# Contiguous copies of dilated queries, a chunked finalize with fewer buffers, and one additional matmul per batch, in a hybrid attention layer

**Profiler page.** The page is one execution under the profiler, slowest core; times in us unless marked ns, Lnnn a source line. Parts: engine busy times, 40 slices in busy tenths (PEclk is TensorE's granted clock), DMA queues, the critical chain, the costliest instruction groups (busy, mean ns, idle before and its releaser), DMA issues. The chain is left out here.

```text
span 1510.8 us, 19100 instructions; the slowest of 8 cores (1492.0 to 1510.8 us)
## 1 busy us (share of the span) xinstructions
PE 1144.5 (76%) x5456; PEld 552.4 (37%) x5456; DVE 860.7 (57%) x1113; ACT 749.0 (50%) x1106; POOL 256.5 (17%) x190
## 2 busy tenths in 40 slices
PE   2787878787878797258654999499499949945987
PEld 1333424333434343134322554245245424522433
DVE  1727372828273643177777666766676676762322
ACT  3838484847566673275566443644644364450000
POOL 2403140404131331021122000200200020020000
PEclk9989989999999999555555555555555555557999
DMA  9953222231313212855453602240260120006998
GB/s 207 168 131 105 95 94 103 97 130 68 131 68 121 78 52 91 222 151 154 122 167 92 188 1 60 77 143 29 60 191 1 56 83 1 1 0 235 301 307 298
DMA packets 134950, 176.72 MB, mean 117 GB/s; under 512 B 8128, under 2 KB 110528, under 8 KB 130752
## 3 DMA queue, kind: packets, MB, share of 16 engines
q1 hardware_dynamic: 125376, 158.21, 33.4%
q0 software_dynamic: 9472, 17.30, 5.7%
HBM read 124.63 MB, written 59.77 MB: 122 GB/s over the span
## 5 line engine op out<-in xcount | busy, mean ns | idle before, releaser
L621 ACT ACTIVATE Pb<-st_ps 128x1024 bf16<-128x1024 f32 x256 | 260.3, 1023 | 335.6 <-PE st_ps L607 244.6
L631 PE MATMUL ot_ps<-Pb,Vt 128*128 128x256 bf16 (+1 forms) x1280 | 262.8, 372 | 154.4 <-DVE Pb L623 135.6
L607 PE MATMUL st_ps<-QTc,KTc 64*128 64x256 bf16 (+1 forms) x1344 | 330.1, 403 | 22.0 <-DMA KTc<-KTs 22.0
L341 PE MATMUL pj_ps<-xsT,w 128*128 128x512 bf16 x1344 | 321.4, 388 | 12.6 <-DVE ta L369 7.8
L623 DVE TENSOR_TENSOR Pb<-Pb,mask_sb 128x1024 bf16<-128x1024 bf16 x256 | 176.0, 692 | 192.8 <-ACT Pb L621 192.5
L631 PEld LDWEIGHTS ot_ps<-Pb,Vt 128*128 128x128 bf16 x1280 | 138.6, 135 | 285.3 <-issue 253.2
L374 POOL TENSOR_TENSOR tc<-ta,tb 128x512 f32<-128x512 f32 x104 | 156.2, 1502 | 414.2 <-DVE tb L372 414.2
L607 PEld LDWEIGHTS st_ps<-QTc,KTc 64*128 64x128 bf16 x1344 | 151.4, 135 | 162.9 <-issue 115.5
L676 POOL TENSOR_TENSOR Rt<-Rt,Gc 128x512 f32<-128x512 f32 x64 | 85.6, 1337 | 657.5 <-ACT Rt L674 657.5
L341 PEld LDWEIGHTS pj_ps<-xsT,w 128*128 128x128 bf16 x1344 | 130.9, 100 | 172.9 <-issue 37.8
L369 DVE SCALAR_TENSOR_TENSOR ta<-pj_ps,gv,cosb 128x512 f32<-128x512 f32 x104 | 77.3, 743 | 142.4 <-PE pj_ps L341 142.3
(11 more groups left out here) (41 smaller groups left out, 848.8 us busy)
## 6 DMA issues: line engine op xcount, KB each, us to landing
xt<-x SPq DMA_DIRECT2D x32, 512.0 KB, 5.8
Vt<-Vs SPq DMA_DIRECT2D x8, 2048.0 KB, 16.2
x<-x SPq DMA_DIRECT2D x32, 512.0 KB, 11.7
out<-o SPq DMA_DIRECT2D x32, 512.0 KB, 11.0
Vs<-vst SPq DMA_DIRECT2D x32, 384.0 KB, 2.5
QTs<-o SPq DMA_DIRECT2D x64, 128.0 KB, 1.8
GTs<-g SPq DMA_DIRECT2D x64, 128.0 KB, 2.0
QTc<-QTs SPq DMA_DIRECT2D x8, 1024.0 KB, 5.7
```

The costliest lines, as they stand in the source:

```text
L341: op(PE, lambda e, pslot=pslot, dc=dc, bs=bs: e.matmul(pj_ps[pslot][:], lhsT=w16[:, dc, col0:col0 + 128], rhs=xsT[bs][:, dc, :], start=(dc ...
L607: op(PE, lambda e: e.matmul(st_ps[stb][:, 128 * pos:128 * pos + n], lhsT=KTc[sl][p0:p0 + 64, tok(kunit)], rhs=QTc[sl][p0:p0 + 64, qsl], st ...
L621: op(ACT, lambda e: e.activation(out=Pb[pb][:], in_=st_ps[stb][:], func=AF.Exp), reads=[r_st[stb]], writes=[r_Pb[pb]])
L631: op(PE, lambda e: e.matmul(ot_ps[ob][:, col:col + n], lhsT=Vt[vs_][:, vunit, 128 * hl:128 * hl + 128], rhs=Pb[pb][:, 128 * pos:128 * pos ...
```

**Starting point.**

| what | value |
|---|---|
| median of 3 executions | 1509.21 us (1508.76 to 1511.2) |
| profiled execution | 1512.31 us; span of its slowest core 1510.8 us, all cores 1492.0 to 1510.8 |
| busy over the span | PE 76%, DVE 57%, ACT 50%, POOL 17% |
| stage 1, to about 606 us | granted clock 0.96 to 1.00 at its end |
| stage 2, windows 632 to 850 and 850 to 1372 us | granted clock 0.51 and 0.50 |
| stage 3, window 1372 to 1511 us | granted clock 0.92 |
| ScalarE exponent of one batch, L621 | 1023 ns, x256 |
| VectorE mask of one batch, L623 | 692 ns, x256 |
| VectorE accumulate: plain copy L660, strided add L663 | 683 ns, 1059 ns |
| one finalize (pair 5) | TensorE's last scores of the next pair begin at 1074.36 us; GpSimd's first multiply at 1077.30; VectorE's masks go on at 1097.29 |

**Task.**

```python
def reference(x, norm_gain, w_in, q_norm_a, k_norm_a, sinks_a, q_norm_b, k_norm_b, w_out):
    ...
        hdn = rmsnorm(x, norm_gain[i])
        proj = jnp.einsum("bsd,de->bse", hdn, w_in[i])
        q_a, k_a, v_a, g_a, q_b, k_b, v_b, g_b = jnp.split(proj, split_at, axis=-1)
        q_a = rope(rmsnorm(...)); k_a = rope(rmsnorm(...))      # 8 heads, 2 key/value heads
        o_a, _, _ = banded_attention(q_a, k_a, v_a, A_WINDOW - 1, sinks=sinks_a[i])
        o_a = o_a.reshape(b, S, A_WIDTH).astype(x.dtype) * jax.nn.silu(g_a)
        q_b = rope(rmsnorm(...)); k_b = rope(rmsnorm(...))      # 8 heads
        o_b = dilated_attention(q_b, k_b, v_b)   # patterns (128,1), (512,4), (2048,16)
        o_b = o_b.reshape(b, S, B_WIDTH).astype(x.dtype) * jax.nn.silu(g_b)
        x = x + jnp.einsum("bse,ed->bsd", jnp.concatenate([o_a, o_b], axis=-1), w_out[i])
```

**Change tried.** Four things change in stage 2. (1) For dilations 4 and 16, GpSimd copies the queries of a pair, in four parts, to a buffer in which each residue class is contiguous; the score matmuls read from it. The copies for the next pair are issued behind the last batch of the same dilation. Keys are still read with the stride. (2) Each batch has one more matmul, 128x128 weights by 512 columns, of mask data into a PSUM bank of its own that nobody reads. (3) To make room, the score buffers fall from three to two, and finalize's `Rt` and `Mx` from eight blocks to two. (4) Finalize stores each block of 512 tokens by itself, eight GpSimd DMAs of 128 KB instead of one of 1 MB.

```diff
--- before.py
+++ after.py
@@ -501,13 +501,18 @@
                 NV = 4
                 Vt = [sb2(f"Vt{i}", [128, 32, 256], BF16) for i in range(NV)]
                 acc = [sb2(f"acc{i}", [128, S], F32) for i in range(2)]
-                Rt = sb2("Rt", [128, S], F32)
-                Mx = sb2("Mx", [128, S], BF16)
+                Rt = sb2("Rt", [128, 2, 512], F32)
+                Mx = sb2("Mx", [128, 2, 512], BF16)
+                QTf = {4: sb2("QTf4", [128, S], BF16), 16: sb2("QTf16", [128, S], BF16)}
+                r_QTf = {4: Res("QTf4"), 16: Res("QTf16")}
                 NP = 4
                 Pb = [sb2(f"Pb{i}", [128, 1024], BF16) for i in range(NP)]
-                NSTB = 3
+                NSTB = 2
                 st_ps = [ps2(f"st_ps{i}", [128, 1024], F32) for i in range(NSTB)]
                 ot_ps = [ps2(f"ot_ps{i}", [128, 512], F32) for i in range(2)]
+                dm_ps = ps2("dm_ps", [128, 512], F32)
+                r_dm = Res("dm")
+                NFILL = 1
 
                 R = lambda n: Res(n)
                 r_mask, r_sinkb, r_lmask = R("mask"), R("sinkb"), R("lmask")
@@ -517,7 +522,7 @@
                 r_Vt = [R(f"Vt{i}") for i in range(NV)]
                 r_acc = [R(f"acc{i}") for i in range(2)]
                 r_Rt = R("Rt")
-                r_Mx = R("Mx")
+                r_Mx = [R("Mx0"), R("Mx1")]
                 r_Pb = [R(f"Pb{i}") for i in range(NP)]
                 r_st = [R(f"st{i}") for i in range(NSTB)]
                 r_ot = [R(f"ot{i}") for i in range(2)]
@@ -526,7 +531,7 @@
                 d_k = [sch.dma_sem(f"d_k{i}") for i in range(2)]
                 d_g = [sch.dma_sem(f"d_g{i}") for i in range(2)]
                 d_v = [sch.dma_sem(f"d_v{i}") for i in range(NV)]
-                d_mx = sch.dma_sem("d_mx")
+                d_mx = [sch.dma_sem(f"d_mx{i}") for i in range(2)]
 
                 op(SP, lambda e: e.dma_start(out=mask_sb[:], in_=masks.rearrange("m p f -> p m f")),
                    writes=[r_mask], dsem=d_c2)
@@ -603,21 +608,34 @@
                         start = r + dil * 128 * b
                         return slice(start, start + dil * 255 + 1, dil)
 
-                    def qk(kunit, qsl, pos, n, first):
+                    def qk(kunit, qunit, pos, n, first):
+                        if dil == 1:
+                            start = 128 * qunit
+                            rhs = QTc[sl][p0:p0 + 64, start:start + n]
+                            rq = r_QTc[sl]
+                        else:
+                            r, b = qunit // nb, qunit % nb
+                            start = r * (S // dil) + 128 * b
+                            rhs = QTf[dil][p0:p0 + 64, start:start + n]
+                            rq = r_QTf[dil]
                         op(PE, lambda e: e.matmul(
                             st_ps[stb][:, 128 * pos:128 * pos + n], lhsT=KTc[sl][p0:p0 + 64, tok(kunit)],
-                            rhs=QTc[sl][p0:p0 + 64, qsl], start=True, stop=True),
-                           reads=[r_KTc[sl], r_QTc[sl]], writes=[r_st[stb]], partial=not first)
+                            rhs=rhs, start=True, stop=True),
+                           reads=[r_KTc[sl], rq], writes=[r_st[stb]], partial=not first)
 
                     u0 = units[0]
-                    qk(u0 if u0 == 0 else u0 - 1, tok(u0), 7, 128, True)
+                    qk(u0 if u0 == 0 else u0 - 1, u0, 7, 128, True)
                     for i in range(3):
                         if not firsts[i + 1]:
-                            qk(units[i], tok2(units[i]), 2 * i, 256, False)
+                            qk(units[i], units[i], 2 * i, 256, False)
                         else:
-                            qk(units[i], tok(units[i]), 2 * i, 128, False)
-                            qk(units[i], tok(units[i + 1]), 2 * i + 1, 128, False)
-                    qk(units[3], tok(units[3]), 6, 128, False)
+                            qk(units[i], units[i], 2 * i, 128, False)
+                            qk(units[i], units[i + 1], 2 * i + 1, 128, False)
+                    qk(units[3], units[3], 6, 128, False)
+                    for _ in range(NFILL):
+                        op(PE, lambda e: e.matmul(dm_ps[:], lhsT=mask_sb[:, 0, 0:128], rhs=mask_sb[:, 1, 0:512],
+                                                  start=True, stop=True),
+                           reads=[r_mask], writes=[r_dm])
                     op(ACT, lambda e: e.activation(out=Pb[pb][:], in_=st_ps[stb][:], func=AF.Exp),
                        reads=[r_st[stb]], writes=[r_Pb[pb]])
                     op(DVE, lambda e: e.tensor_tensor(out=Pb[pb][:], in0=Pb[pb][:], in1=mask_sb[:, mi, :], op=ALU.mult),
@@ -666,26 +684,42 @@
                 def finalize(c, sl):
                     for j in range(NBLK):
                         cs_ = slice(512 * j, 512 * j + 512)
+                        jb = j % 2
                         ra0, ra1 = r_accb[0][j], r_accb[1][j]
-                        op(ACT, lambda e, cs_=cs_: e.activation(out=Rt[0:64, cs_], in_=acc[0][64:128, cs_], func=AF.Ln),
-                           reads=[ra0], writes=[r_Rtb[j]])
-                        op(ACT, lambda e, cs_=cs_: e.activation(out=Rt[64:128, cs_], in_=acc[1][0:64, cs_], func=AF.Ln),
-                           reads=[ra1], writes=[r_Rtb[j]], partial=True)
-                        op(ACT, lambda e, cs_=cs_: e.activation(out=Rt[:, cs_], in_=Rt[:, cs_], func=AF.Exp, scale=-1.0),
-                           reads=[], writes=[r_Rtb[j]])
-                        op(POOL, lambda e, cs_=cs_: e.tensor_tensor(out=Rt[:, cs_], in0=Rt[:, cs_], in1=Gc[sl][:, cs_],
-                                                                    op=ALU.mult),
-                           reads=[r_Gc[sl]], writes=[r_Rtb[j]])
-                        op(DVE, lambda e, cs_=cs_: e.tensor_tensor(out=Mx[0:64, cs_], in0=acc[0][0:64, cs_],
-                                                                   in1=Rt[0:64, cs_], op=ALU.mult),
-                           reads=[ra0, r_Rtb[j]], writes=[r_Mx], partial=(j > 0))
-                        op(DVE, lambda e, cs_=cs_: e.tensor_tensor(out=Mx[64:128, cs_], in0=acc[1][64:128, cs_],
-                                                                   in1=Rt[64:128, cs_], op=ALU.mult),
-                           reads=[ra1, r_Rtb[j]], writes=[r_Mx], partial=True)
-                    op(POOL, lambda e: e.dma_start(out=MTs[c], in_=Mx[:]), reads=[r_Mx], writes=[r_MTs[c]],
-                       dsem=d_mx)
-
-                r_Rtb = [Res(f"Rt{j}") for j in range(NBLK)]
+                        rR = r_Rtb[jb]
+                        op(ACT, lambda e, cs_=cs_, jb=jb: e.activation(out=Rt[0:64, jb, :], in_=acc[0][64:128, cs_],
+                                                                       func=AF.Ln),
+                           reads=[ra0], writes=[rR])
+                        op(ACT, lambda e, cs_=cs_, jb=jb: e.activation(out=Rt[64:128, jb, :], in_=acc[1][0:64, cs_],
+                                                                       func=AF.Ln),
+                           reads=[ra1], writes=[rR], partial=True)
+                        op(ACT, lambda e, jb=jb: e.activation(out=Rt[:, jb, :], in_=Rt[:, jb, :], func=AF.Exp, scale=-1.0),
+                           reads=[], writes=[rR])
+                        op(POOL, lambda e, cs_=cs_, jb=jb: e.tensor_tensor(out=Rt[:, jb, :], in0=Rt[:, jb, :],
+                                                                           in1=Gc[sl][:, cs_], op=ALU.mult),
+                           reads=[r_Gc[sl]], writes=[rR])
+                        op(DVE, lambda e, cs_=cs_, jb=jb: e.tensor_tensor(out=Mx[0:64, jb, :], in0=acc[0][0:64, cs_],
+                                                                          in1=Rt[0:64, jb, :], op=ALU.mult),
+                           reads=[ra0, rR], writes=[r_Mx[jb]])
+                        op(DVE, lambda e, cs_=cs_, jb=jb: e.tensor_tensor(out=Mx[64:128, jb, :], in0=acc[1][64:128, cs_],
+                                                                          in1=Rt[64:128, jb, :], op=ALU.mult),
+                           reads=[ra1, rR], writes=[r_Mx[jb]], partial=True)
+                        op(POOL, lambda e, cs_=cs_, jb=jb: e.dma_start(out=MTs[c][:, cs_], in_=Mx[:, jb, :]),
+                           reads=[r_Mx[jb]], writes=[r_MTs[c]], dsem=d_mx[jb], partial=(j > 0))
+
+                def deinterleave(c, dil):
+                    sl = c % 2
+                    L = S // dil
+                    src = QTc[sl][:].rearrange("p (i r) -> p r i", r=dil)
+                    dst = QTf[dil][:].rearrange("p (r i) -> p r i", r=dil)
+                    nparts = 4
+                    rr = dil // nparts
+                    for q in range(nparts):
+                        op(POOL, lambda e, q=q: e.tensor_copy(out=dst[:, q * rr:(q + 1) * rr, :],
```

(10 more changed lines are left out.)

**Outcome.** Run time went down by 2.0%.

| | before | changed kernel |
|---|---|---|
| median of ten executions each | 1511.1 us | 1481.6 us |
| ratio, with 95% interval | 1 | 0.9801 (0.9769 to 0.9832) |

The account below looks back on a forecast made before the run. The prediction took TensorE to bound the attention loop, at a granted clock of 0.50. Loops -132 us, finalize +64, copies +10 and last store -5 gave about -60 us: 1450 us predicted, range 1385 to 1600.

Parts of the forecast that it names:

- The clock rises: Attention loop, TensorE: the filler was expected to raise the granted clock from 0.50, cutting TensorE to about 1.3 us per batch.
- The sign itself: Attention before the change: the clock's one rise, reading 0.93, came when ten value matmuls followed each other without a gap.
- The reason given for it: Attention loop: the filler uses all 128 rows and lengthens TensorE's dense stretches, so the clock should rise; no separate size.
- The size of the loop gain: Attention batches: 1.55 us without dilation and 1.85 with it, VectorE then bounding; -51 and -81, in sum -132 us.
- the step that failed: Finalize: GpSimd's store in each block waits for VectorE's products, making a serial chain; +8 us per pair, +64 us.
- The old block: Finalize before the change: one block was put at about 2.5 us.
- The new block: Finalize after the change: one block as a serial chain with handovers was put at about 3.5 us.
- Contiguous queries: Attention, dilation 16: scores fall from 2.10 to 1.1 us per batch, 64 us less over 64 batches.
- The copies on GpSimd: GpSimd: the dilation-16 query copies stand ahead of finalize, costing about +10 us.
- Two score buffers instead of three: Attention loop: fewer score buffers cost little, as ScalarE needs 1.02 us per batch.
- The last store: End of finalize: the last store is smaller, saving 5 us.

**Why the prediction was right in its direction and wrong in its size.**

**The main cause.** The change speeds up the attention loops by 129 us and takes 94 us of that back in finalize; 30 us remain of 1511. The loops gain because a dummy matmul of 512 columns and 128 rows per batch brings TensorE's clock from 1.2 to 2.4 GHz for 324 us of attention (3 us before), and because contiguous queries shorten the scores of dilation 16 from 2.10 to 0.69 us (1.07 at the low clock). Finalize loses because GpSimd issues a store in each of its eight blocks, and its in-order stream then waits for VectorE before the next multiply. Built up in three steps: cutting the store alone takes the old kernel from 1511.1 to 1596.6 us; adding contiguous queries, with the smaller buffers that make room for them, gives 1543.7; adding the filler gives 1481.6. That is +85, -53 and -62 us; as ratios to the kernel before they are 1.059, 1.0226 and 0.9801, with intervals that lie apart.

**The clock rises: right.** The prediction read the 0.93 in the window where ten value matmuls followed each other as a sign that the filler would raise the clock. It does: with the filler the granted clock is 1.00 in most of the inner part of each dilated pair, without it 0.50 throughout, and the kernel without it takes 1543.7 us. The sign itself was weak, and there was luck in it. At the end of another pair of the kernel before, ten value matmuls follow each other just so (1.89 us of them at 1070.31 us), and the clock stays at 0.50; three of its eight cores show no rise at all in attention. Before the change TensorE could be busy for 60.00 of the 60 us from 1260 to 1320 and stay at 0.50, so a busy TensorE in the profile did not mean the high clock. The Trainium skill, page "TensorE: Matmul & The Clock Gate", section "What's actually happening", has it that "the default state is throttled, and activity releases the throttle". That TensorE was busy for those 60 us and not released is where this trace goes against the simple reading of that sentence; that the clock takes just two levels, as the same section says, agrees.

**The reason given for it: right in part.** The prediction named the filler's 128 rows and the denser stretches. With the same columns on 64 rows the high clock lasted 166 us instead of 324 and the time was 1543.2 us. So the filler on half the rows still raised the clock, but for half the time, and at 1543.2 us it gained nothing over no filler at all (1543.7 us). How much the denser stretches add was not tested.

**The size of the loop gain: -132 forecast, -129 measured, by two misses that cancel.** At the high clock batches are cheaper than forecast: 1.32 us without dilation (1.55 forecast) and 1.54 to 1.6 with it (1.85). The forecast had left VectorE 0.10 to 0.18 us of gaps in each batch; in the trace it begins an instruction up to 0.1 us before the record of the one before ends (mask 0.69 and accumulate 1.08 us, every 1.58 us). Over all 256 batches that would have been about 128 x 0.62 + 64 x 0.38 + 64 x 1.37 = 191 us, an estimate from these rows and the 1.94, 1.98 and 2.97 us of before. Some 60 us of it are lost because the clock falls in each finalize, in which TensorE stands still for about 28 us, and has to rise again: in the pair that starts at 976 us it is back at 987, after batches of 2.36 us each with the filler on top. It also falls once inside a pair, in three of the four dilated pairs of the slowest core, where the kernel completes the batches in flight before the last eight and TensorE waits twice for 0.96 us: from 1038 to 1052 us the clock is 0.50 again. On the median core 134 of the 447 us of loops run at the low level, about 99 of them at the start of a pair and 36 later; at 2.36 instead of 1.32 us a batch that is 134 / 2.36 x 1.04 = 59 us, an estimate. The prediction counted the high clock from the first batch to the last, so that the total of -132 was met by luck.

**Finalize: the step that failed.** The prediction saw the serial chain and put a block at 3.5 us against 2.5 now, +8 us a pair, +64 in all, with +10 for the copies. Measured is +94 in all, 20 us more than these two. The old block was right: from GpSimd's first multiply to VectorE's last product the kernel before takes 20.0 us for eight blocks. The new block was put too short. It takes 4.02 us, and the stretch of eight 31.0 us, +11 a pair and +88 in all. The forecast's multiply, products and issue were 1.3, 0.7 to 1.1 each and 0.6 us, which even with the shortest products leaves 0.2 us for handovers between engines; measured are 1.17, 0.68, 0.69 and 0.58, and 0.90 us of handovers. The largest is 0.60 us between the end of the products and the start of the store's issue. That this order is the cause and not the two-deep buffers or the copies is shown from both sides: with the store alone cut into eight, on eight-deep buffers and without copies, the finalizes take 250 us instead of 161, so that 5 us are left of the 94 for buffers and copies; and in the changed kernel, with the same instructions but each store behind the next block's multiply, they fall from 255 to 202 and the kernel takes 1428.7 us. Why they do not fall to 161 shows in the timelines: a product waits for a store to land before it may write one of two buffers (with four-deep ones the finalizes take 189 us), and VectorE's second product takes 2.11 us beside GpSimd's multiply.

With the loops 3 us short of the forecast and 8 us missed at the last store (below), these 20 us make up the difference between the -63 us of the prediction's sum and the -32 of the measured one.

**Contiguous queries: right, and worth more than forecast.** Forecast were 1.1 us for the scores of dilation 16 at the low clock and 64 us over all. At the low clock they do take 1.07 instead of 2.10 us, and without the filler the loops sum to 515 us instead of 576, 61 less. But their larger part is joint with the filler: without it, they and the smaller buffers gave the kernel 53 us; with it, reading the queries with their stride costs 120 us, since scores of stride 4 do not get faster with the clock (1.09 us at either) and the clock falls to 0.50 in dilation 16.

**The copies on GpSimd: small, as forecast.** They stand ahead of a dilated pair's finalize for 9.3 us, but ScalarE's first results are ready only 1.5 us before they end. One mask of VectorE beside them takes 1.60 us instead of 0.69. The Trainium skill, page "GPSIMD Engine Reference", section "1. Specifications", lists GpSimd's SBUF interfaces as shared with VectorE, with contention when a VectorE instruction has two SBUF inputs; the mask has two, and this row agrees. Two masks beside the copies for dilation 4 do not show it: they take 0.80 and 0.82 us, and one just before those copies began took 0.80 too.

**Two score buffers instead of three: little, as forecast, where a run shows it.** At the low clock, without the filler, a batch of dilation 1 takes 1.93 us with two buffers as it did with three. At the high clock no run has three.

**The last store: wrong in sign.** A smaller last store was to save 5 us; the gap from the last product to the output projection grew from 12.5 to 15.9 us. With the store alone cut into eight in the kernel before it is 15.6 us, so it is the cut that lengthens it; by what path was not tested.

**What to carry to other kernels.**

When a store, or anything that waits, is put into an engine's in-order stream inside a pipelined loop, ask which work of the next block stands behind it. Here moving each store behind the next block's multiply is worth 53 us, more than the change as a whole, and costs no memory. Where the granted clock is 0.50 with TensorE busy, look for what raises it before cutting instructions; and price a clock-bound loop for the batches that still run at the low level after each pause, because there the filler costs its full time.

**What the runs showed of the hardware that was not expected.**

- Scores whose queries are read with a stride of 4 bf16 elements take 1.09 us per batch at both clock levels, contiguous ones 1.03 at the low and 0.62 at the high. With a stride of 16 they take 2.09 us at the low level. The Trainium skill, page "SBUF — State Buffer", section "Door 1: The DMA port swizzle", says that up to 8 bf16 elements can be strided for free. At the low clock that agrees with the 1.09 us; at the high clock stride 4 costs 0.47 us, so the measurement decides against it for a matmul's moving operand.
- The same 512 columns per batch on 64 rows instead of 128 held the high clock for 166 us instead of 324.
- Between the end of VectorE's products and the start of GpSimd's issue of the store 0.60 us pass, against 0.17 us from GpSimd's multiply to VectorE's product.
- A VectorE product of 64x512 takes 0.69 us with GpSimd idle and is recorded with 2.11 us where GpSimd's multiply of 128x512 and the issue of a store run beside it.
